# Log-decay sums of a gated delta rule as two fp32r products in place of one fp32 product

### What is the reference?

```python
g = -jnp.exp(a_log.astype(f32)) * jax.nn.softplus(a_raw.astype(f32) + dt_bias.astype(f32))
...
G = jnp.cumsum(gc, axis=-1)
...
decay = jnp.exp(jnp.where(causal, G[..., :, None] - G[..., None, :], -jnp.inf))
kk = jnp.einsum('bhcid,bhcjd->bhcij', kc, kc)
tri = jnp.where(strict, bc[..., :, None] * kk * decay, 0.0) + jnp.eye(CHUNK, dtype=f32)
...
qk = jnp.einsum('bhcid,bhcjd->bhcij', qc, kc) * decay
```

### What does the change do?

The log decays are split into a rounded fp32r part and the fp32r remainder by VectorE at the head of the stage, and the table `upto` is copied as fp32r. GpSimd makes a `g_after` of each part, and TensorE adds two fp32r products in the same bank.

```diff
-    gm = m.arena("g_after", [P, 2, COLS], 112)
+    gm = (m.arena("g_after_hi", [P, 2, COLS], 112, F32R), m.scratch("g_after_lo", [P, 2, COLS], 66, F32R))
+    upto = m.small("upto_rounded", [P, P], 4 * KB, F32R)
+    g_parts = [m.small(f"g_log_{n}", [P, TT, GH], 4608 + 256 * i, F32R) for i, n in enumerate(("hi", "lo"))]
...
+    g_split = m.sem("g_log_split")
...
-                pool.tensor_tensor(heads(gm[:, p % 2, :]), m.after.unsqueeze(1).to_broadcast([P, 4, P]),
-                                   m.g[:, c, hs].unsqueeze(2).to_broadcast([P, 4, P]), ALU.mult).then_inc(gm_ready, 1)
-
+                for part, rows in zip(gm, g_parts):
+                    ins = pool.tensor_tensor(heads(part[:, p % 2, :]), m.after.unsqueeze(1).to_broadcast([P, 4, P]),
+                                             rows[:, c, hs].unsqueeze(2).to_broadcast([P, 4, P]), ALU.mult)
+                ins.then_inc(gm_ready, 1)
+
+            pool.wait_ge(g_split, 3)
             after_of(0)
             after_of(1)
...
-                pe.matmul(bank[:, o, :], m.upto, gm[:, p % 2, :], start=True, stop=False)
+                for part in range(2):
+                    pe.matmul(bank[:, o, :], upto[:, :], gm[part][:, p % 2, :], start=(part == 0), stop=False)
...
+            dve.tensor_copy(g_parts[0][:, :, :], m.g[:, :, :]).then_inc(g_split, 1)
+            dve.wait_ge(g_split, 1)
+            dve.tensor_tensor(g_parts[1][:, :, :], m.g[:, :, :], g_parts[0][:, :, :], ALU.subtract).then_inc(g_split, 1)
+            dve.tensor_copy(upto[:, :], m.upto).then_inc(g_split, 1)
             dve.tensor_copy(unit[:, :], m.ident)
```

### What did one profiled run look like?

One profiled execution on the slowest core, in us unless ns is written; L12 is line 12 of the kernel. 1 busy time (PEld: TensorE's weight loads), 2 busy tenths in 40 slices (PEclk: granted clock), 3 DMA queues, 4 the chain that ended last, 5 costly groups with the idle time before them and its releaser, 6 DMA issues. The chain is left out here.

```text
span 1700.4 us, 26105 instructions
## 1 busy us (share of the span) xinstructions
PE 1616.7 (95%) x11092; PEld 1148.4 (68%) x11092; DVE 872.1 (51%) x1285; ACT 641.8 (38%) x1086; POOL 82.0 (5%) x69
## 2 busy tenths in 40 slices
PE   7999999988999999999998899998989999999997
PEld 4787888767765344434443388887778798888886
DVE  4345554198761212221222477744537648585768
ACT  4325774323541111111111334225466445454445
POOL 0010000000010000000000012211230000000000
PEclk9999999999999999999999999999999999999999
DMA  9221011266279999999999922210002170505111
GB/s 375 97 99 50 2 50 50 99 227 220 71 310 414 428 431 429 430 431 431 428 430 431 405 92 99 99 50 1 4 4 75 37 260 1 198 16 183 49 51 50
DMA packets 68764, 323.38 MB, mean 190 GB/s; under 512 B 6604, under 2 KB 11036, under 8 KB 55080
## 3 DMA queue, kind: packets, MB, share of 16 engines
q1 hardware_dynamic: 67768, 319.51, 47.2%
q10 hardware_dynamic: 880, 2.20, 0.3%
HBM read 315.41 MB, written 6.29 MB: 189 GB/s over the span
## 5 line engine op out<-in xcount | busy, mean ns | idle before, releaser
L3659 DVE TENSOR_TENSOR mlp_w_lo<-ring,mlp_w_hi 128x1024 fp32r<-128x1024 f32 x84 | 102.4, 1222 | 93.5 <-ACT mlp_w_hi L3594 93.4
L2226 PE MATMUL bank<-ring,xinT 128*64 128x512 f32 x528 | 117.8, 594 | 3.6 <-DMA ring<-w_gate 3.6
L2226 PE MATMUL bank<-expert_slab,xinT 128*64 128x512 f32 x480 | 107.2, 594 | 2.4 <-DMA expert_slab<-w_gate 2.4
L259 PE MATMUL bank<-h4T_hi,mlp_w_hi 128*128 128x512 f32 (+1 forms) x288 | 105.5, 366 | 0.3 <-PEq L3244 0.3
L259 PE MATMUL bank<-h4T_lo,mlp_w_hi 128*128 128x512 f32 (+1 forms) x288 | 105.2, 365 | 0.0
L259 PE MATMUL bank<-h4T_hi,mlp_w_lo 128*128 128x512 f32 (+1 forms) x288 | 105.2, 365 | 0.0
L3594 ACT ACTIVATE mlp_w_hi<-ring 128x1024 fp32r<-128x1024 f32 x84 | 88.8, 1058 | 38.5 <-PE bank L3548 38.5
L259 PE MATMUL bank<-hT_hi,in_w_hi 128*128 128x512 f32 (+1 forms) x256 | 96.7, 378 | 1.8 <-ACT v L630 1.8
L259 PE MATMUL bank<-hT_hi,in_w_lo 128*128 128x512 f32 (+1 forms) x256 | 89.8, 351 | 0.0
L259 PE MATMUL bank<-hT_lo,in_w_hi 128*128 128x512 f32 (+1 forms) x256 | 89.5, 349 | 0.0
L2226 PEld LDWEIGHTS bank<-ring,xinT 128*64 128x64 f32 x528 | 37.1, 137 | 76.5 <-issue 72.4
(11 more groups left out here) (526 smaller groups left out, 3663.9 us busy)
## 6 DMA issues: line engine op xcount, KB each, us to landing
expert_slab<-w_down SPq DMA_DIRECT2D x18, 2048.0 KB, 26.6
ring<-w_up SPq DMA_DIRECT2D x17, 2048.0 KB, 21.9
ring<-w_gate SPq DMA_DIRECT2D x16, 2048.0 KB, 20.4
expert_slab<-w_gate SPq DMA_DIRECT2D x15, 2048.0 KB, 21.7
expert_slab<-w_up SPq DMA_DIRECT2D x15, 2048.0 KB, 23.3
ring<-mlp_w SPq DMA_DIRECT2D x15, 2048.0 KB, 8.6
ring<-w_down SPq DMA_DIRECT2D x14, 2048.0 KB, 24.3
ring<-w_ada SPq DMA_DIRECT2D x8, 2048.0 KB, 7.7
```

The lines of the kernel that those rows point to most:

```text
L259: mm = pe.matmul(out, x, y, start=(start and i == 0), stop=(stop and i == 2))
L2226: mm = pe.matmul(bank[half * H:(half + 1) * H, b, :], xin[:, 4 * r + k, (e % 2) * H:(e % 2 + 1) * H], expert_part(m, s, k, half), start=(r ...
L3659: dve.tensor_tensor(lo, weight_source(unit), hi, ALU.subtract).then_inc(w_lo, 1)
```

### How long did it take before?

| what | value |
|---|---|
| time, median of 3 runs | 1703.44 us (1702.52 to 1707.43) |
| span of the profiled execution | 1700.4 us |
| PE busy (TensorE products) | 1616.7 us, 95% |
| DVE busy (VectorE) | 872.1 us, 51% |
| ACT busy (ScalarE) | 641.8 us, 38% |
| POOL busy (GpSimd) | 82.0 us, 5% |
| POOL idle before `g_after`, released by PE L2705 | 25.1 us in 6 waits |

### Did it help?

The kernel needs nearly the same time, 0.21% more.

| what | before | after |
|---|---|---|
| time, median of 20 runs each | 1706.01 us (1702.22 to 1710.14) | 1710.23 us (1705.60 to 1712.95) |
| ratio to before, 95% interval | | 1.0021 (1.0013 to 1.0030) |
| span of the profiled execution | 1700.4 us | 1705.6 us |
| PE / DVE / ACT / POOL busy, us | 1616.7 / 872.1 / 641.8 / 82.0 | 1619.0 / 872.8 / 641.9 / 90.9 |
| pair stage, VectorE's first operation to the inverse's first product | 47.10 us | 49.90 us |

A forecast was written before the change was run, and what follows sets the result against it. It took ScalarE to bound the pair stage between 1172 and 1180 us and TensorE from 1180 us; 2.0 us lost at the start against 1.8 us won later made nothing, so 1703.5 us, range 1700.5 to 1706.5.

The forecast's parts named there:

- The outcome it held likeliest: Whole program: time within 0.3% of before, chance 0.91; faster by over 0.3% had 0.04, slower by over 0.3% 0.05.
- The opening is late because GpSimd's added multiplies hold VectorE: Start of the pair stage: four GpSimd multiplies in place of two hold VectorE's opening operations; ScalarE's sums about 2 us later.
- The shorter product wins 0.4 us in each of six pairs, of which 1.8 us remain: Last six of eight pairs: two fp32r products could return 2.5 us; waits for VectorE's reads leave 1.8 us.
- GpSimd's second multiply is hidden in the steady pairs: Steady pairs: the added GpSimd multiply, about 1 us per pair, was claimed to cost no time.
- The sum is nothing: Whole change: 2.0 us lost at the start, 1.8 us won later, so no change, 1703.5 us likeliest.
- the strongest way to a slower end: Pair stage: longer idle start keeps TensorE's granted clock low longer, VectorE swallows every pair's gain; about 1707.5 us, no separate chance.

### Why was the prediction wrong?

It forecast no change, 1703.5 us with a range to 1706.5, as 2.0 us lost in the opening against 1.8 us won by the shorter product. Measured were 1710.23 us against 1706.01, a ratio of 1.0021 (1.0013 to 1.0030). 2.6 us of the miss lie in the base: the three runs of before then known had a median of 1703.44 us, twenty have 1706.01. The rest is the change's, and its 3.6 us would have left the range from the lower base too. The outcome it held likeliest, a time within 0.3% of before, did come, but not for its reason: gain and loss did not cancel, and the clock added a loss.

**The main cause of the measured outcome is TensorE's granted clock.** With the change, TensorE does the dots of the first pair, those of the fourth pair and the first products of the next stage at 1.2 GHz in place of 2.4. The first pair's dots take 3.0 to 3.4 us in place of 1.8, the fourth's 2.7 to 2.9 in place of 1.9, and the pair stage 49.3 to 50.2 us in three profiles, against 47.10 and 47.09 in two of before. The first 64 passes of the next stage (64x64 each) take 3.4 to 3.6 us in place of 2.05. Stage and these passes together are 3.6 to 4.4 us longer in the three profiles. Filling TensorE's wait in the opening with 14 small products whose results are thrown away, and leaving all else of the change in place, brought the stage to 47.48 us in both of its profiles and the time to 1.0001 of before (0.9989 to 1.0013), where the changed kernel beside it took 1.0027 (1.0014 to 1.0040). Over all 44 runs of the changed kernel the mean time is 1709.0 us at a mean clock of 0.9827, over 87 runs of before 1706.2 us at 0.9854, over 24 runs of the filled kernel 1706.2 us at 0.9855. The Trainium skill, "TensorE: Matmul & The Clock Gate", Part 1, says that the gate follows how busy TensorE has been of late; the filled kernel agrees, since with more work in the wait the dots behind it ran at 2.4 GHz.

**By one profile of each part, it takes both parts of the change.** With only GpSimd's and VectorE's additions, and the product left in fp32, the stage took 48.03 us with the clock at 1.00 throughout. With only the two fp32r products (both of the rounded part, the remainder left out) it took 46.36 us. With both, but GpSimd's second pair of multiplies held back so that the sums came 0.19 us late in place of 0.93, it took 47.01 us. In none of the three did the fourth pair's dots fall to half clock, and the first pair's took 2.5 us at most. Only the whole change has both spells. That late sums and a shorter product together leave TensorE too little to do in the opening is the reading that fits all of these; the wait by itself was not varied in steps. With the first pair's product run twice, which gives TensorE its work back and leaves the sums late, the stage took 47.48 us, but the time came out at 1.0013 (1.0001 to 1.0025): the stage bears the reading out, the time of that kernel does not. Of the 2.4 us between the changed kernel's first profile (49.90) and the filled one (47.48), 1.4 lie before the third pair's dots. The fourth pair adds 1.6, and 0.65 of that comes back in the fifth, where the filled kernel waits longer.

Step by step:

- *The opening is late because GpSimd's added multiplies hold VectorE.* Right in kind, over-sized: 2.0 us were expected, 0.93 were measured. VectorE's copy of 2048 elements per partition took 1.97 us beside the multiplies and 1.23 us with two of them held back; GpSimd's multiply that met the copy took 2.02 us in place of 1.03. The sums themselves were not slowed (2.09 us for three, 2.10 before). The Trainium skill, "SBUF — State Buffer", Who interferes with whom, says that when a VectorE and a GpSimd operation both need the port pair that the two engines share, the one that comes second is blocked until the whole instruction of the first is done; the times of the copy and of that multiply agree.
- *The shorter product wins 0.4 us in each of six pairs, of which 1.8 us remain.* Over-sized. From the product to the next group it is 0.55 us in place of 0.86, so 0.31. In two of the late pairs nothing is left: TensorE waits 0.43 us for VectorE to read a bank of values, and the pair takes 4.89 us as before. The two products alone won 0.74 us in the stage.
- *GpSimd's second multiply is hidden in the steady pairs.* In the changed kernel it was. With the opening's wait filled it was not: in the fifth pair it held a VectorE multiply of 32 elements to 1.07 us, TensorE waited 1.09 us for VectorE, and the pair took 5.54 us in place of 4.89.
- *The sum is nothing.* Without the clock it is: the late sums cost 0.93 us by themselves, the products win 0.74, and with the wait filled the stage was 0.38 us above before and the time that of before. The step that failed is the one that left the clock to the unlikely case: that a longer idle start keeps TensorE's granted clock low for longer stood in the sentence on the strongest way to a slower end, at 1707.5 us, and not in the sum. What the runs showed in its place is the clock's price: 1.8 to 2.7 us in the stage (49.3 to 50.2 us against 47.48 with the wait filled) and 1.3 to 1.5 at the start of the next. The half clock in the opening of before cost nothing, since the stage takes 47.10 us with it and 47.09 without; that gave no sign of what the same clock costs once it reaches the dots.

What stays open: why the clock falls once more at the fourth pair, in all three profiles of the changed kernel and in no other. Just ahead of it TensorE runs 24 passes of only 8 columns, in 2.6 us, and ahead of the spell at the start of the next stage it stands idle for 2.0 us; but it does both in every kernel, most often without a spell behind. Filling the opening takes the fourth pair's spell away too, but nothing was run between the two. How often an execution escapes was not settled either: in one set of 12 runs, 8 of the changed kernel lay as low as before, and its ratio there was 1.0002 (0.9986 to 1.0018). Those low times need not be escapes: the one that was profiled, 1704.62 us, had a stage of 50.17 us.

### What carries over to other kernels?

Making a product cheaper where TensorE is already waiting, and making what it waits for later, can together cost more than the product saves: the wait grows by both, and the clock of the work behind it may halve. Before pricing a saving, look at the granted clock of the stretch and of the work right behind it, and ask whether the change makes TensorE busier or idler there. An effect of 0.2% needs several profiles of the stage itself, and runs of both kernels side by side: single sets of 12 runs of the same changed kernel gave 1.0002 and 1.0027.

### What did the runs show of the hardware?

- A spell at half clock is dear or free by what runs in it: in before 3.4 us at half clock in a stretch that waited for other engines cost nothing (47.10 against 47.09 us), in the changed kernel it fell on dots back to back and made 1.8 us into 3.0 to 3.4.
- An execution's time follows its mean granted clock: over 87 runs of before, from 1701.0 to 1712.5 us, the correlation of the two is -0.82. The Trainium skill, "TensorE: Matmul & The Clock Gate", Part 1, says that the number of matmuls at the low clock when a kernel starts differs between runs of one and the same kernel; here it is a stretch inside the kernel that differs: of two profiles of before, one has 3.4 us at half clock in the pair stage, one has none.
- VectorE's operations beside GpSimd are held unequally: a bf16 operation of 128 elements per partition took 0.91 us beside a GpSimd multiply and 0.19 without one, while the sums over 512 elements took 0.7 us each either way.
